# State sums of two tiles in fp32r, and the sample state on VectorE

### What does this kernel compute?

```python
xbc = silu(causal_conv(sxbc))            # x: 32 heads of 64, B and C: 4 groups of 128
dt = softplus(sdt + dt_bias); da = dt * a
# state that a chunk leaves, and the state carried to the next one
decay = exp(cs[:, :, -1:] - cs)
st = einsum('bclgn,bclghp->bcghpn', b, x * dt * decay)
h = total * h + st
# a sample token has one step of the same recurrence
h = exp(da) * h0 + (dt * x) B ;  y = h . C + d_skip * x
```

### What does the change do?

The state sum takes two x tiles at a time: both halves of the transposed and decayed x are written as high and low fp32r parts (`x_hi`, `x_lo`, new buffers), B likewise, and one sum of 3 times 7 products with 256 columns takes the place of two sums of 7 fp32 products with 128. VectorE makes the parts in `keep_turned` and in the new `split_turned`, which stands in different places of a step; the sum comes a step later. The sample's state step (three operations of 512 elements for each group) goes from GpSimd to VectorE, its readout (`sample_y`) behind the row's eviction, and in the last group both come three steps later than the readout did. Some steps of the segment sums and of the normalisation move.

```diff
-def at_state(b): return at_conv(b) + (4 if b < LAST_X else 6)
+def at_state(b): return at_conv(b) + (5 if b < LAST_X else 8)
...
-    return at_conv((1 + 4) * (g + 1)) + ((4, 6, 9, 11, 13, 16, 15) if g < GROUPS - 1 else (4, 6, 9, 10, 4, 12, 8))[stage]
+    return at_conv((1 + 4) * (g + 1)) + ((4, 6, 9, 11, 13, 16, 16) if g < GROUPS - 1 else (4, 6, 9, 10, 4, 12, 11))[stage]
...
-    return AT_SAM_VALUES + 2 if g == 0 else at_ssd(g - 1, 3) + 4
+    return AT_SAM_VALUES + 2 if g == 0 else at_ssd(g - 1, 3) + 7
...
+def pairs_before(b):
+    return x_tiles_before(b) // 2
+
+
+def ends_pair(b):
+    return 0 <= X_TILES[b] < ZT and X_TILES[b] % 2 == 1
...
+        b_hi, b_lo = (sb(n, [P, PRE], F32R) for n in ("b_hi", "b_lo"))
+        xw = sb("xw", [P, 4 * P])
+        x_hi, x_lo = (sb(n, [P, NPC, 2, P], F32R) for n in ("x_hi", "x_lo"))
...
-                    if s == at_ssd(g, 4) + 1:
-
-                        sam_h, sam_t = sam_of(g)
-                        pool.wait_ge(state_in, 16 * (g + 1))
-                        pool.wait_ge(sam_cols, g + 1)
-                        pool.wait_ge(bc_kept, g + 1)
-                        pool.tensor_tensor(sam_h, sam_h, over(dec_col, NS), ALU.mult).then_inc(sam_step, 1)
-                        pool.tensor_tensor(sam_t, middle(bc_sam[:, 0:P], 4), over(xdt_col, NS), ALU.mult).then_inc(sam_step, 1)
-                        pool.wait_ge(sam_step, 2 * (g + 1))
-                        pool.tensor_tensor(sam_h, sam_h, sam_t, ALU.add).then_inc(sam_new, 1)
...
+                    if j == (1 if b < LAST_X else KS - 1) and b > 1 and X_TILES[b - 1] < ZT:
+                        split_turned(b - 1, 1)
...
-                if x_tiles_before(b):
-                    dve.wait_ge(st_done, x_tiles_before(b))
                 src = m0[:, 0:(c1 - c0) * P]
                 if n >= ZT:
-                    dve.tensor_copy(b_tok[:, c0 * P:c1 * P], src).then_inc(xw_kept, 1)
+                    if pairs_before(b):
+                        dve.wait_ge(st_done, pairs_before(b))
+                    part = slice(c0 * P, c1 * P)
+                    dve.tensor_copy(b_hi[:, part], src).then_inc(b_high, 1)
+                    dve.wait_ge(b_high, 2 * (n - ZT) + half + 1)
+                    dve.tensor_tensor(b_lo[:, part], src, b_hi[:, part].bitcast(F32), ALU.subtract).then_inc(xw_kept, 1)
...
+                    if x_tiles_before(b) or half:
+                        dve.wait_ge(x_low, 2 * x_tiles_before(b) + half)
...
+            def split_turned(b, half):
+
+                m = x_tiles_before(b)
+                c0, c1 = (0, 4) if half == 0 else (4, NPC)
+                x = xw[:, 0:(c1 - c0) * P].rearrange("p (c d) -> p c d", d=P)
+                dve.wait_ge(xw_kept, 2 * (b - 1) + half + 1)
+                if pairs_before(b):
+                    dve.wait_ge(st_done, pairs_before(b))
+                dve.tensor_copy(x_hi[:, c0:c1, m % 2, :], x).then_inc(x_high, 1)
+                dve.wait_ge(x_high, 2 * m + half + 1)
+                dve.tensor_tensor(x_lo[:, c0:c1, m % 2, :], x, x_hi[:, c0:c1, m % 2, :].bitcast(F32), ALU.subtract).then_inc(x_low, 1)
...
+            def sample_state(g):
+
+                sam_h, sam_t = sam_of(g)
+                dve.wait_ge(state_in, 16 * (g + 1))
+                dve.wait_ge(sam_cols, g + 1)
+                dve.wait_ge(bc_kept, g + 1)
+                dve.tensor_tensor(sam_h, sam_h, over(dec_col, NS), ALU.mult).then_inc(sam_step, 1)
+                dve.tensor_tensor(sam_t, middle(bc_sam[:, 0:P], 4), over(xdt_col, NS), ALU.mult).then_inc(sam_step, 1)
+                dve.wait_ge(sam_step, 2 * (g + 1))
+                dve.tensor_tensor(sam_h, sam_h, sam_t, ALU.add).then_inc(sam_new, 1)
+
+            def sample_y(g):
+
+                (sam_h, sam_t), tiles = sam_of(g), slice(4 * g, 4 * g + 4)
+                dve.wait_ge(sam_new, g + 1)
+                did(dve.tensor_tensor(sam_t, sam_h, middle(bc_sam[:, P:], 4), ALU.mult))
+                settled()
+                did(dve.tensor_reduce(y_col, sam_t, AX.X, ALU.add))
+                did(dve.tensor_tensor(dt_col, xc_xb[:, tiles, SC], par[:, C_DK + 4 * g:C_DK + 4 * g + 4], ALU.mult))
+                settled()
+                did(dve.tensor_tensor(y_col, y_col, dt_col, ALU.add))
+                settled()
+                dve.tensor_tensor(z[:, tiles, DC], z[:, tiles, DC], y_col, ALU.mult).then_inc(sam_y, 1)
...
-                if s == at_ssd(g, 6):
-
-                    sam_h, sam_t = sam_of(g)
...
+                    if g < GROUPS - 1:
+                        sample_state(g)
+                if s == at_ssd(g, 6) and g == GROUPS - 1:
+                    sample_state(g)
+                    sample_y(g)
+                if s == at_ssd(g, 5) + (14 if g == GROUPS - 2 else 3):
...
+                for g in range(GROUPS - 1):
+                    if s == at_ssd(g, 6):
+                        sample_y(g)
...
-                    if s == at_state(b) + 1 and X_TILES[b] < ZT:
+                    if s == at_state(b) + 1 and ends_pair(b):
                         n = X_TILES[b]
-                        dve.wait_ge(st_done, x_tiles_before(b + 1))
-                        dve.tensor_copy(h_t[:, n * P:(n + 1) * P], m0[:, 384:512]).then_inc(st_read, 1)
+                        dve.wait_ge(st_done, pairs_before(b + 1))
+                        dve.tensor_copy(h_t[:, (n - 1) * P:(n + 1) * P], m0[:, 256:512]).then_inc(st_read, 1)
...
+                split = [(b, s - at_turn(b, 0) - 1) for b in range(1, NX)
+                         if X_TILES[b] < ZT and (s == at_turn(b, 0) + 1 or b == LAST_X and s == at_turn(b, 1) + 1)]
+                early = any(s == at_ssd(g, 4) + 2 for g in range(GROUPS - 1)) or s > at_conv(LAST_X)
+                for b, half in split if early else ():
+                    split_turned(b, half)
...
+                for b, half in () if early else split:
+                    split_turned(b, half)
...
-                if half == 0 and x_tiles_before(b):
-                    pe.wait_ge(st_read, x_tiles_before(b))
+                if half == 0 and pairs_before(b):
+                    pe.wait_ge(st_read, pairs_before(b))
...
-                for c in range(NPC):
-                    mm = pe.matmul(m0[:, 384:512], chunk(b_tok, c), chunk(xw, c), start=c == 0, stop=c == NPC - 1)
+                pe.wait_ge(x_low, 2 * x_tiles_before(b + 1))
+                for n, (bt, x) in enumerate(((b_hi, x_hi), (b_hi, x_lo), (b_lo, x_hi))):
+                    for c in range(NPC):
+                        mm = pe.matmul(m0[:, 256:512], chunk(bt, c), x[:, c, :, :], start=n == 0 and c == 0, stop=n == 2 and c == NPC - 1)
...
-                    if s == at_state(b) and X_TILES[b] < ZT:
+                    if s == at_state(b) and ends_pair(b):
```

More of the change, by code:

```diff
@@ L214, in build_program @@
 def build_program():
-    nc = bass.Bass("TRN2", target_bir_lowering=False)
+    nc = bass.Bass("TRN2", target_bir_lowering=False, dynamic_dma_scratch_size=1024)
     din = lambda n, s: nc.dram_tensor(n, s, F32, kind="ExternalInput").ap()
@@ L281, in build_program @@
         kv_room = sb("kv_room", [P, 4096])
-        room = sb("room", [P, 2 * ROW + 2 * PRE])
+        room = sb("room", [P, 2 * ROW])
+        with nc.sbuf_tensor("norm_room", [P, ROW + NM], F32) as norm_room:
+            pass
+        b_hi, b_lo = (sb(n, [P, PRE], F32R) for n in ("b_hi", "b_lo"))
+        xw = sb("xw", [P, 4 * P])
+        x_hi, x_lo = (sb(n, [P, NPC, 2, P], F32R) for n in ("x_hi", "x_lo"))
         rs_row = sb("rs_row", [P, ROW])
@@ L335, in build_program @@
         x_raw, cv = room[:, 0:ROW], room[:, ROW:2 * ROW]
-        b_tok, xw = room[:, 2 * ROW:2 * ROW + PRE], room[:, 2 * ROW + PRE:]
-        n_even, n_odd, n_t0 = room[:, 0:ROW], room[:, ROW:2 * ROW], room[:, 2 * ROW:3 * ROW]
+        n_even, n_odd, n_t0 = room[:, 0:ROW], room[:, ROW:2 * ROW], norm_room[:, 0:ROW]
         n_t = [n_t0, n_t1[:]]
-        rs_own, rs_mem = rs_row[:, PRE:], room[:, 3 * ROW:3 * ROW + NM]
+        rs_own, rs_mem = rs_row[:, PRE:], norm_room[:, ROW:]
         chunk = lambda v, c: v[:, c * P:(c + 1) * P]
@@ L385, in build_program @@
         turned, xw_kept, st_done, st_read = (sem(n) for n in ("turned", "xw_kept", "st_done", "st_read"))
+        b_high, x_high, x_low = (sem(n) for n in ("b_high", "x_high", "x_low"))
         att_scored, att_biased, att_exp, att_normed = (sem(n) for n in ("att_scored", "att_biased", "att_exp", "att_normed"))
@@ L868, in keep_turned @@
                 dve.wait_ge(turned, 2 * (b - 1) + half + 1)
-                if x_tiles_before(b):
-                    dve.wait_ge(st_done, x_tiles_before(b))
                 src = m0[:, 0:(c1 - c0) * P]
                 if n >= ZT:
-                    dve.tensor_copy(b_tok[:, c0 * P:c1 * P], src).then_inc(xw_kept, 1)
+                    if pairs_before(b):
[4 more added lines that the diff above has]
+                    dve.tensor_tensor(b_lo[:, part], src, b_hi[:, part].bitcast(F32), ALU.subtract).then_inc(xw_kept, 1)
```

(8 more changed lines are left out.)

### Where does the old version spend its time?

How to read it: one execution, slowest core, us unless ns; L and a number is a source line. 1 busy time by engine, 2 the same in 40 slices (tenths; PEclk the granted TensorE clock), 3 DMA queues, 4 the chain that set the end, 5 groups by cost and what they waited for, 6 DMA issues and landing times.

```text
span 610.8 us, 12935 instructions; the slowest of 8 cores (607.8 to 610.8 us)
## 1 busy us (share of the span) xinstructions
PE 600.5 (98%) x4646; PEld 586.2 (96%) x4646; DVE 333.8 (55%) x655; ACT 192.7 (32%) x315; POOL 110.7 (18%) x115
## 2 busy tenths in 40 slices
PE   7999999999999999999999999999999999999995
PEld 7998899999999999999999999999999999999995
DVE  3779578474343377466647547664643664654112
ACT  5467632242424242124412112441232252401012
POOL 0000012121111131133214113321311340120001
PEclk8999999999999999999999999999999999999999
DMA  7997655565224334354333345433334443779991
GB/s 220 335 322 251 210 205 211 195 204 194 91 87 165 102 115 133 127 189 123 134 120 127 129 131 166 137 136 124 130 130 131 158 119 105 259 214 302 295 302 68
DMA packets 28733, 105.33 MB, mean 172 GB/s; under 512 B 3936, under 2 KB 5632, under 8 KB 28160
## 3 DMA queue, kind: packets, MB, share of 16 engines
q1 hardware_dynamic: 28528, 103.99, 51.6%
q10 hardware_dynamic: 144, 0.52, 0.2%
HBM read 99.66 MB, written 4.85 MB: 171 GB/s over the span
## 4 chain that ended last, share of the span: by engine, by line
PE 96%; DMA 1%; DVE 1%; issue 1%; ACT 0%; DVEq 0%; SPq 0%; ACTq 0%
PE xp L1233 37%; PE ob L1215 33%; PE xp L1215 5%; PE m L1269 4%; PE m L1262 3%; DMA kv_room<-mem 1%; PE ob L1177 1%; PE m L1346 1%; PE xp L1192 1%; PE ob L1192 1%; PE xp L1177 1%; PE ob L1180 1%; PE xp L1197 1%; PE ob L1197 1%; PE xp L1249 1%
## 5 line engine op out<-in xcount | busy, mean ns | idle before, releaser
L1215 PE MATMUL ob<-u_own,raw 128*128 128x129 f32 (+1 forms) x1408 | 172.6, 276 | 0.5 <-DVE own_q L783 0.3
L1215 PEld LDWEIGHTS ob<-u_own,raw 128*128 128x128 f32 x1408 | 165.4, 191 | 4.2 <-issue 4.1
L706 POOL TENSOR_TENSOR row_lo<-raw,row_hi 128x256 fp32r<-128x256 f32 x80 | 72.3, 904 | 376.1 <-ACT row_hi L550 376.0
L1233 PE MATMUL xp<-u_hi,row_hi 128*128 128x344 f32 x480 | 108.3, 334 | 0.0
L1233 PE MATMUL xp<-u_hi,row_lo 128*128 128x344 f32 x480 | 101.7, 320 | 0.0
L1233 PE MATMUL xp<-u_lo,row_hi 128*128 128x344 f32 x480 | 101.6, 320 | 0.0
L861 DVE SCALAR_TENSOR_TENSOR room<-room,par_sb 128x1028 f32<-128x1028 f32 x60 | 83.7, 1395 | 25.5 <-ACT room L570 21.3
L550 ACT ACTIVATE row_hi<-raw 128x256 fp32r<-128x256 f32 x80 | 33.1, 414 | 197.4 <-PE xp L1233 190.2
L1233 PEld LDWEIGHTS xp<-u_lo,row_hi 128*128 128x128 f32 x480 | 80.7, 188 | 0.0
L1233 PEld LDWEIGHTS xp<-u_hi,row_lo 128*128 128x128 f32 x480 | 80.4, 188 | 0.0
L1233 PEld LDWEIGHTS xp<-u_hi,row_hi 128*128 128x128 f32 x480 | 77.2, 189 | 0.0
(11 more groups left out here) (281 smaller groups left out, 650.7 us busy)
## 6 DMA issues: line engine op xcount, KB each, us to landing
raw<-w_main SPq DMA_DIRECT2D x80, 640.0 KB, 3.9
raw<-w_out SPq DMA_DIRECT2D x44, 512.0 KB, 5.5
raw<-w_head SPq DMA_DIRECT2D x23, 512.0 KB, 10.3
x_row_sb<-x_row SPq DMA_DIRECT2D x4, 896.0 KB, 13.5
kv_room<-cs_rows SPq DMA_DIRECT2D x4, 512.0 KB, 5.2
kv_room<-mem SPq DMA_DIRECT2D x2, 512.0 KB, 9.0
own<-keys SPq DMA_DIRECT2D x1, 1024.0 KB, 5.5
own<-vals SPq DMA_DIRECT2D x1, 1024.0 KB, 7.5
```

The source lines that it names most:

```text
L706: pool.tensor_tensor(row_lo[r][:], raw[t % RAW_SLOTS][:, KT * P:], row_hi[r][:].bitcast(F32), ALU.subtract).then_inc(row_low, 1)
L1215: mm = pe.matmul(bank(t)[:, 0:n], raw[t % RAW_SLOTS][:, k * P:(k + 1) * P], v, start=k == 0 and first_out(t), stop=k == KT - 1 and last_ou ...
L1233: mm = pe.matmul(xp[:, p, 0:PIECE], wt, u[:, k, p * PIECE:(p + 1) * PIECE], start=k == 0 and n == 0, stop=k == KT - 1 and n == 2)
```

### What were the times without the change?

| what | before |
|---|---|
| median of 3 runs (lowest to highest) | 612.49 us (612.31 to 613.9) |
| time of the profiled execution | 613.01 us |
| span of its slowest core (all 8: 607.8 to 610.8) | 610.8 us |
| granted TensorE clock, all cores | 0.996 to 0.998 |
| TensorE matmul busy | 600.5 us, 98% |
| VectorE busy | 333.8 us, 55% |
| ScalarE busy | 192.7 us, 32% |
| GpSimd busy | 110.7 us, 18% |
| chain that ended last | TensorE 96%, DMA 1%, VectorE 1%, issue 1% |
| idle time of TensorE by releaser | the longest is 1.6 us, once |
| VectorE busy from 300 to 480 us | 100.4 of 180 us |
| VectorE busy from 480 to 534 us | 31.3 of 54 us |

### What did the forecast say?

The prediction took TensorE, busy 98% of the span, to bound the kernel. From 612.5 us it took 4.8 saved by the paired state sums and added 0.3 lost, making 608.0 us, range 605.5 to 611.5.

### Faster or slower?

Change in run time: +1.5%.

The kernel after took 621.91 us (median of 6 runs, 621.19 to 622.99) against 612.45 us (6 runs): a ratio of 1.0152, 95% interval 1.0134 to 1.0169, so 9.5 us slower.

What follows compares the result with a forecast made beforehand.

Steps and rivals of the forecast that it cites:

- a pair's sum takes 2.52 us instead of 3.12: State sums on TensorE: one sum of 21 fp32r passes for two x tiles, 2.52 us where it took 3.12.
- only work or a wait moves the end: TensorE, busy 98% of the span: only work taken from it, or a wait put in front, moves the end.
- VectorE goes to 387 us: VectorE's busy time goes from 334 to about 387 us of 611, 63%, and stays below its limit.
- its new work fits into its waits before the row's eviction: VectorE at the row's eviction: most new work expected to fit in its waits for TensorE, some 2.2 us each.
- The 46.2 us of waiting: VectorE's total wait for TensorE before 21 evictions, 46.2 us, taken as room for the new work.
- About 0.3 us are lost in all: About 0.3 us lost in all around the new VectorE work, most in the last group, where steps are short.
- the 4.8 us: Saving on TensorE's chain from the shared state sums: eight pairs save 4.8 us.
- the prediction's own sum: Whole kernel: 612.5 - 4.8 + 0.3 = 608.0 us, range 605.5 to 611.5.
- no chain showed it on GpSimd: Sample state leaving GpSimd: no chain shows it there; on VectorE it adds 12 operations of 0.68 us, 8 us.
- The strongest way to the other side: Late evictions: TensorE waits 0.7 us at ten or so rows, plus 1 us; 615.7 us; chance of slower 0.11.

### Why was the prediction wrong?

The main cause of the loss is one wait. In the last group the change does the sample's state step and its readout on VectorE, three steps later than the readout stood, and leaves the sum of z, which needs the readout, where it was. TensorE then stands idle for 3.0 us before that sum. In that wait or just behind it half of the cores or more fall to 1.2 GHz for some microseconds, and in some executions one or more pairs of cores later go to a granted clock of 0.81 for the rest of the kernel; the slowest core sets the time. Shown from both sides: with the square, sum and normalisation of z alone moved three steps later, all other work of the change kept, the kernel took 609.74 us against 612.92 of the kernel before in the same set; and the kernel before with the late sample alone, four steps later, waited 3.9 us there and took 627.72 us.

Point by point:

- *TensorE bounds the kernel, and a pair's sum takes 2.52 us instead of 3.12.* Right: the sum measured 2.52 us, and from the first row matmul to the last, with seven of the eight pairs between, a core took 426.2 us instead of 430.3. But the prediction went on that only work or a wait moves the end of such a kernel; here the clock did too.
- *VectorE goes to 387 us and its new work fits into its waits before the row's eviction.* Right: 380.8 us, and only one eviction, the last, kept TensorE waiting, for 0.4 us. The 46.2 us of waiting that it spread over 21 evictions stood before 17 of them.
- *About 0.3 us are lost in all, most of it in the last group.* This is the step that failed. The new waits in the last group are 4.4 us: 3.0 for the sum of z, 0.7 for ScalarE's function of the last row, 0.4 for that row's eviction and 0.3 for a bank. They ate the 4.8 us: in the profiled execution, cores whose clock held ended where they did before. With 4.4 in place of 0.3 the prediction's own sum is 612.1 us, out of its range before any clock. Of the sample step it said only that no chain showed it on GpSimd; I had summed VectorE's work in that group and not followed who needs its results. TensorE's sum of z needs squares of z on ScalarE and two additions on GpSimd, and the squares have two inputs from VectorE, the gated y and the sample's readout. In the kernel before, the readout ended at 538.86 us and the gated y at 543.71; GpSimd was done at 545.99, 3.65 us before TensorE came to the sum. After, the gated y was there at 538.78 and the readout at 544.84: the move made it the last input by 6 us.
- *The clock.* The prediction had no term for it. From rows: 32 passes at the low clock took 6.12 us instead of 3.57, 2.6 us more; and from 559 us on, what another core did in 42.6 us would take a core at 0.81 about 42.6 x 271/228 = 50.6 us, an estimate, 8 us more. Together 10.6 us; the four cores that fell were 9.5 to 13.4 us behind those that did not. Where no core stayed at 0.81, in seven of ten executions of a later set, the change took 613.3 to 614.5 us.
- *The strongest way to the other side: late evictions in ten or so rows.* The direction came true by another way; the rows' evictions were not late.

With the wait taken out, what is left of the change is worth 3.2 us (interval 2.5 to 4.3), not 4.8: an own tile then waits 1.2 us for its bank behind the sample step, and the 0.7, 0.4 and 0.3 us remain. The loss also depends on how many cores fall: in the first measurement all six executions were at 621.2 us or more, in the later set three of ten. Why the two sets differ is open.

### What carries over to other kernels?

When work moves to a later step, list who waits for its result, and move the asker too: here one number, the step of a sum, is the difference between 614.22 us (613.3 to 622.4) and 609.74. In a kernel that TensorE fills to 98%, price an idle time there with the clock that may go with it: 3 us of waiting cost up to 10 us more. And look at the cores one by one before the groups of instructions: a kernel that is slower on four cores and level on the others has another cause than one that is slower on all.

### What did the runs show of the hardware?

In the last group a wait of 3.9 us on TensorE went with a granted clock of 0.50 on all eight cores, waits of 3.0 us on 11 of 16 and waits of 2.4 us on one of four; none of the waits of up to 2.0 us there did (the four cores that waited 1.7 to 2.0 us stood at 0.81 already). So at 2.4 and 3.0 us some cores fell and some did not, in one and the same execution. Some fell in the wait, as core 1 above, others up to 1.3 us behind it. The stretch at 0.50 lasted about 3.4 us on twelve cores and about 6.8 us on eight.

The 0.81 was not expected. Where the kernel before stays whole, it came only on pairs of neighbouring cores (0 and 1, 2 and 3, 4 and 5, 6 and 7); in the profiled executions only after both had been at 0.50, 4.6 to 8 us after they were back at 1.00, and it held to the end of their matmuls. On the chip where the kernel before took 631.2 us it came without a stretch at 0.50 too. The Trainium skill, in "TensorE: Matmul & The Clock Gate", section "Seeing it yourself", names a third level of 13/16, 81.2%, set for a whole die by a current limit. The size agrees with the trace; the extent does not, since in an execution of the kernel after cores 2 and 3 stood at 0.81 while 0 and 1, of the same die, were back at 1.00 (227 passes of core 3 from 570 to 600 us against 272 of core 1). What decides which pair falls is open: two other pairs came back from 0.50 in the same execution and kept 1.00.
